# A two-block transformer kernel: four norms cut into "all tiles but the last" and "the last", their evictions shared by two engines

## The edit

Each of the four norms takes its tiles in two parts: all but the last, and the last. ACT takes a square root for each part. DVE scales the rows of each part, with a reciprocal for each. PE transposes the first part into the four banks of the ring before the last tile is there, then adds the last tile's transposes and goes on with the other four banks. DVE evicts the even column blocks, ACT the odd ones (`Identity` with scale and bias). In layer 0's retrieval stage ACT takes the squares of tiles 0 and 1 for the next norm after tiles 1 and 2, and DVE scales tiles 0 to 2 before it adds the last tile to x.

```diff
             def norm_transposes(g0, base, n):
 
+                pe.wait_ge(xn_ready, base + n - 1)
+                for j in range(RING):
+                    claim(g0 + j)
+                    for t in range(n - 1):
+                        transpose(bank(g0 + j)[:, t * P:(t + 1) * P], xn[:, t, j * P:(j + 1) * P])
                 pe.wait_ge(xn_ready, base + n)
                 for j in range(DC):
-                    claim(g0 + j)
-                    for t in range(n):
+                    if j >= RING:
+                        claim(g0 + j)
+                    for t in range(n - 1 if j < RING else 0, n):
                         last = transpose(bank(g0 + j)[:, t * P:(t + 1) * P], xn[:, t, j * P:(j + 1) * P])
                     last.then_inc(ring_full[(g0 + j) % RING], 1)
...
-            def norm(tiles, before, buf):
+            def squares(a, b, before, buf):
 
                 last = 0
-                for t in range(tiles):
+                for t in range(a, b):
                     if before is not None:
                         act.wait_ge(x_new, before + t + 1)
                     if last and buf is not None:
                         need(last)
                     last = did(A(xn[:, t, :] if buf is None else buf, x[:, t, :], ACT.Square,
                                  accum_out=ss[:, t:t + 1]))
-                need(last)
-                A(ss[:, 4:4 + tiles], ss[:, 0:tiles], ACT.Sqrt, scale=1.0 / D, bias=K("eps")).then_inc(std_ready, 1)
+                return last
+
+            def norm(g0, tiles, before, buf, l, which, ahead=0):
+
+                for a, b in ((ahead, tiles - 1), (tiles - 1, tiles)):
+                    need(squares(a, b, before, buf))
+                    a = 0 if b < tiles else a
+                    A(ss[:, 4 + a:4 + b], ss[:, a:b], ACT.Sqrt, scale=1.0 / D, bias=K("eps")).then_inc(std_ready, 1)
+                for j in range(1, DC, 2):
+                    g = g0 + j
+                    filled(act, g)
+                    for st in range(tiles // 2):
+                        ins = A(hT[:, j, st * SEQ:(st + 1) * SEQ], bank(g)[:, st * SEQ:(st + 1) * SEQ], ACT.Identity,
+                                scale=amod[:, l, which, j, st:st + 1],
+                                bias=mod[:, l, 3 * which * DC + j, st:st + 1])
+                    ins.then_inc(ring_free[g % RING], 1)
...
-                norm(4, XNEW["exp", 0] - 4 if l else None, None)
+                norm(s.norm1, 4, XNEW["exp", 0] - 4 if l else None, None, l, 0, ahead=2 if l else 0)
...
-                norm(n, XNEW["out", l] - n, mtmp[:, :, :].rearrange("p b t -> p (b t)"))
+                norm(s.norm2, n, XNEW["out", l] - n, mtmp[:, :, :].rearrange("p b t -> p (b t)"), l, 1)
...
                     head_pairs(act, t, n, weights)
+                    if l == 0 and 1 <= t < n - 1:
+                        squares(t - 1, t, XNEW["exp", 0] - 4, None)
...
-            def norm(g0, tiles, l, which):
-
-                dve.wait_ge(std_ready, STD[("norm1", "norm2")[which], l])
-                v = did(V.reciprocal(rstd[:, 0:tiles], ss[:, 4:4 + tiles]))
+            def norm_rows(a, b, l, which):
+
+                dve.wait_ge(std_ready, STD[("norm1", "norm2")[which], l] + (a > 0))
+                v = did(V.reciprocal(rstd[:, a:b], ss[:, 4 + a:4 + b]))
                 need(v)
-                for t in range(tiles):
+                for t in range(a, b):
                     V.tensor_scalar(xn[:, t, :], x[:, t, :], rstd[:, t:t + 1], None, ALU.mult)\
                         .then_inc(xn_ready, 1)
-                for j in range(DC):
+
+            def norm_columns(g0, tiles, l, which):
+                for j in range(0, DC, 2):
                     g = g0 + j
                     filled(dve, g)
                     for st in range(tiles // 2):
...
-                v = scales(l, 0)
-                need(v)
-                norm(s.norm1, 4, l, 0)
+                if l == 0:
+                    need(scales(l, 0))
+                    norm_rows(0, 3, l, 0)
+                norm_rows(3, 4, l, 0)
+                norm_columns(s.norm1, 4, l, 0)
...
                 for t in range(n):
                     add_to_x(s.out + t, t, xtmp[:, t % 2, :])
-                norm(s.norm2, n, l, 1)
+                norm_rows(0, n - 1, l, 1)
+                norm_rows(n - 1, n, l, 1)
+                norm_columns(s.norm2, n, l, 1)
...
                         dve.wait_ge(x_new, XNEW["out", l] + t)
+                if l == 0:
+                    norm_rows(0, n - 1, 1, 0)
                 add_to_x(s.exp + n - 1, n - 1, ytmp)
```

More of the change, by code:

```diff
@@ L578, in build @@
             for k in ("norm1", "lat", "heads", "conv", "norm2"):
-                STD[k, l] = n_std.take() + 1
+                STD[k, l] = n_std.take(2 if k in ("norm1", "norm2") else 1) + 1
         for i in range(4):
```

## What the kernel has to compute

```python
def rmsnorm(x, g):
    y = xf * lax.rsqrt(jnp.mean(xf * xf, axis=-1, keepdims=True) + EPS)
    return (y * g.astype(jnp.float32)).astype(x.dtype)

def modulate(h, shift, scale):
    return h * (1.0 + scale[:, None, :]) + shift[:, None, :]

def peer_ffn(h, w_query, sub_keys, u_tab, v_tab):
    ...
        q = (hc @ w_query).reshape(PEER_CHUNK, PEER_HEADS, 2, D_KEY // 2)
        ...
        u = jnp.take(u_tab, eid, axis=0)
        act = jax.nn.gelu(jnp.einsum('chkd,cd->chk', u, hc)) * gate
        v = jnp.take(v_tab, eid, axis=0)
        return jnp.einsum('chk,chkd->cd', act, v)
...
    for i in range(DEPTH):
        ...
        x, ctx = mixer_sublayer(x, ctx, (sh1, sc1, gt1), (csh1, csc1, cgt1), lp, rope, update_ctx)
        x = x + gt2[:, None, :] * peer_ffn(modulate(rmsnorm(x, g_norm2[i]), sh2, sc2), ...)
        if update_ctx:
            ctx = ctx + cgt2[:, None, :] * peer_ffn(modulate(rmsnorm(ctx, g_norm2[i]), csh2, csc2), ...)
```

## Where the time went without the edit

| | before |
|---|---|
| median of 3 runs | 3757.06 us |
| lowest and highest run | 3748.95, 3757.89 us |
| profiled execution's own time, and its span | 3757.15 us, 3755.3 us |
| mean granted TensorE clock, of full speed | 0.969 |
| busy: PE, DVE, POOL, ACT | 82%, 57%, 29%, 26% |
| DMA read from HBM over the span | 276 GB/s |
| chain that ended last: PE, DMA, DVE, issue | 42%, 33%, 9%, 8% |
| layer 0 norm1: first row of `xn` starts, evictions end | 45.07, 56.34 us |
| layer 0 norm2: the same | 565.84, 577.13 us |
| layer 1 norm1: the same | 1933.16, 1944.63 us |
| layer 1 norm2: the same | 2226.76, 2232.68 us |

### Profiler output for the unedited kernel

One profiled execution on the slowest core, in us unless ns is written; L12 is line 12 of the kernel. 1 busy time (PEld: TensorE's weight loads), 2 busy tenths in 40 slices (PEclk: granted clock), 3 DMA queues, 4 the chain that ended last, 5 costly groups with the idle time before them and its releaser, 6 DMA issues.

```text
span 3755.3 us, 34521 instructions
## 1 busy us (share of the span) xinstructions
PE 3069.3 (82%) x9132; PEld 1642.0 (44%) x9132; DVE 2133.7 (57%) x4928; ACT 984.9 (26%) x2897; POOL 1098.3 (29%) x848
## 2 busy tenths in 40 slices
PE   7689998777777777777777997777777889987998
PEld 5354444222322322232244863223222657764675
DVE  5887824677667767677657126766765422213323
ACT  1240002333333333333323112433332310023101
POOL 0200001555555555555511004555555000000000
PEclk9899999999999999999998999999999999998999
DMA  6125523999999999999941339999999324341343
GB/s 250 67 85 206 214 85 152 422 422 422 422 421 422 419 422 422 422 419 422 422 182 45 113 119 377 422 422 422 422 422 421 149 106 155 143 157 39 135 151 112
DMA packets 133023, 1037.42 MB, mean 276 GB/s; under 512 B 14768, under 2 KB 14896, under 8 KB 16304
## 3 DMA queue, kind: packets, MB, share of 16 engines
q0 software_dynamic: 110592, 805.36, 51.6%
q1 hardware_dynamic: 22320, 230.70, 16.3%
HBM read 1034.94 MB, written 1.05 MB: 276 GB/s over the span
## 4 chain that ended last, share of the span: by engine, by line
PE 42%; DMA 33%; DVE 9%; issue 8%; ACT 4%; POOL 2%; POOLq 0%; ACTq 0%; DVEq 0%; SPq 0%
DMA hT_b<-in_uv_tab,arena 28%; PE ring L1100 9%; PE ring L927 7%; PE wide L1017 6%; PE wide L945 5%; PE wide L1112 4%; DMA arena<-in_uv_tab,arena 4%; PE ring L1054 3%; PE ring L932 2%; POOL hT_b L1541 2%; PE ring L973 2%; DVE arena L1620 2%; DVE arena L1705 1%; PE ring L735 1%; ACT arena L1366 1%
## 5 line engine op out<-in xcount | busy, mean ns | idle before, releaser
L1017 PE MATMUL wide<-arena 128*128 128x512 f32 x2304 | 1074.6, 610 | 351.8 <-ACT arena L1366 351.8
L1541 POOL DMA_INDIRECT arena<-in_uv_tab,arena x576 | 779.3, 1353 | 648.2 <-PE wide L1017 556.7
L1975 DVE CUSTOM_DVE_ANT_0 arena<-arena,xn 128x1024 f32<-128x1024 f32 x576 | 704.0, 1224 | 383.9 <-DMA arena<-in_uv_tab,arena 371.4
L1017 PEld LDWEIGHTS wide<-arena 128*128 128x128 f32 x2304 | 418.1, 191 | 980.0 <-ACT arena L1366 558.7
L1017 PE MATMUL wide<-hT_b,arena 128*128 128x512 f32 x768 | 358.4, 610 | 119.5 <-ACT arena L1366 119.5
L1357 ACT ACTIVATE arena<-arena 128x2 f32<-128x2 f32 x384 | 78.7, 205 | 1226.1 <-DVE arena L1975 1226.1
L1100 PE MATMUL ring<-hT_b,wbuf 128*128 128x256 f32 x1536 | 343.7, 383 | 2.4 <-ACT hT_b L1378 2.4
L1541 POOL DMA_INDIRECT hT_b<-in_uv_tab,arena x192 | 260.0, 1354 | 227.2 <-PE wide L1017 178.5
L1100 PEld LDWEIGHTS ring<-hT_b,wbuf 128*128 128x128 f32 x1536 | 295.2, 192 | 62.0 <-issue 23.2
L1975 DVE CUSTOM_DVE_ANT_0 hT_b<-hT_b,xn 128x1024 f32<-128x1024 f32 x192 | 234.9, 1224 | 147.3 <-DMA hT_b<-in_uv_tab,arena 147.3
L1017 PEld LDWEIGHTS wide<-hT_b,arena 128*128 128x128 f32 x768 | 139.3, 191 | 337.9 <-ACT arena L1366 197.7
(11 more groups left out here) (268 smaller groups left out, 3056.1 us busy)
## 6 DMA issues: line engine op xcount, KB each, us to landing
wbuf<-in_w_ffn SPq DMA_DIRECT2D x48, 1536.0 KB, 6.3
wbuf<-in_w_mod_rows SPq DMA_DIRECT2D x44, 1024.0 KB, 5.1
wbuf<-in_w_m SPq DMA_DIRECT2D x16, 2048.0 KB, 8.2
arena<-in_uv_tab,arena POOLq DMA_INDIRECT x576, 12.5
wbuf<-in_w_out SPq DMA_DIRECT2D x4, 2048.0 KB, 7.6
wbuf<-in_w_query SPq DMA_DIRECT2D x4, 2048.0 KB, 7.7
wbuf<-in_lru_in SPq DMA_DIRECT2D x4, 2048.0 KB, 11.7
wbuf<-in_w_a SPq DMA_DIRECT2D x4, 1344.0 KB, 12.0
```

The costliest lines, as they stand in the source:

```text
L1017: last = mm(wbank(g)[:, h * 512:(h + 1) * 512], dg[:, k % SLOTS, :], uv[k % SLOTS][:, D + h * 512:D + (h + 1) * 512], start=False, stop=False,
L1541: nc.gpsimd.indirect_dma_start(uv[k % SLOTS], None, w["uv_tab"], bass.IndirectOffsetOnAxis(ap=ixf[:, par, k:k + 1], axis=0))\
L1975: V.tensor_tensor_reduce(u, u, xn[:, t, :], 1.0, 0.0, ALU.mult, ALU.add, dots[:, par, k:k + 1]).then_inc(dot_done, 1)
```

## A guess before measuring

The prediction took serial DVE and ACT work at the norms, with PE idle, as the bound. Savings of 4.4, 2.2, 6 and 3.2 us made 15.8, less 1 to 2 us: from 3757 us to 3743 us, between 3735 and 3751.

## Measured

Change in run time: -0.28%.

In one comparison the changed kernel took 3744.38 us (median of 7 runs, 3737.17 to 3748.79) against 3753.32 us before (7 runs, 3748.95 to 3757.89): a ratio of 0.9972, 95% interval 0.9962 to 0.9983, so 10.5 us faster, between 6.4 and 14.3. A later comparison of the same two kernels gave 0.9971 (0.9960 to 0.9981). The profiled run of after took 3739.54 us.

A forecast was written before the change was run, and what follows sets the result against it.

The forecast's parts named there:

- the 2.2 us of layer 0 norm1: At layer 0's first norm: saves 2.2 us the same way as layer 0 norm2; its table load does not move ahead.
- All four norms lie on the chain, so what one saves reaches the end.: At each norm PE idles while waits run through DVE and ACT; savings there sum to 15.8 us.
- PE's transposes set the pace once two engines evict: Behind each norm's last row: remaining transposes take 3.3 to 4.6 us plus about half a microsecond, replacing 1.1 + 7.34 us.
- Layer 0 norm2, 4.4 us: At layer 0's second norm: PE transposes all 32 from about 565.1 us, ending near 572.7 instead of 577.1: 4.4 us.
- Layer 1 norm1, 6 us net of a delayed update: Layer 1's first norm: early rows delay the update about 1.2 us; evictions end near 1938, not 1944.6: 6 us net.
- Layer 1 norm2, 3.2 us: Layer 1's second norm: trades 3.72 us of evictions for transposes, loses table load and one row: saves 3.2 us.
- The squares between the retrieval tiles, 1 to 2 us taken off: In retrieval: two squares delay ACT about 1.1 us each, mostly covered by gathers' 12.5 us; 1 to 2 us deducted.
- The way to the other side, a clock that falls and stays low behind the norms: PE's clock falls at transposes, staying low into 20.6 us of query matmuls and the like: 3768 us; slower given 0.03.

## Afterwards

### Why the prediction was right, and where it was wrong

It was right on the direction and near in size: 3743 us forecast, 3744.4 measured, and a ratio of 0.9972 (0.9962 to 0.9983). Part of that nearness is luck. The forecast started from 3757 us, the median of the first three runs, where seven runs give 3753.3; of the 14 us of saving forecast, the comparison shows 10.5, between 6.4 and 14.3. The measured 0.28% falls just within the "within 0.3%" that got a chance of 0.27, not "faster by over 0.3%", which got 0.70; the interval reaches over both. And errors of the sum cancelled: most of the 2.2 us of layer 0 norm1 got lost, while the clock added 1.7 us behind layer 0 norm2.

The main cause of the measured outcome is that PE stands idle, or at half clock, for less time at three of the four norms. The change has two halves, the split of each norm's tiles into all but the last and the last, and the sharing of its evictions by DVE and ACT. By the traces, from the end of the last update of x (in layer 1 norm1 from the start of the last dot product) to the first query matmul or, in layer 1 norm1, the first matmul behind the norm, it was 23.2, 25.6 and 14.5 us before and 16.8, 20.2 and 11.5 after, 14.8 us in all; a second trace of the same kernel showed 14.3. Both halves are needed. With the evictions shared and nothing else, the three stretches were 4.5 us shorter and the ratio was 0.9976 (0.9966 to 0.9987). With the split and nothing else they were 8.3 us shorter and the ratio was 0.9983 (0.9973 to 0.9993).

Point by point:

- "All four norms lie on the chain, so what one saves reaches the end." This step failed. The 2.2 us expected of layer 0 norm1 did not get past DVE's next work, which began only 0.9 us earlier (55.44 instead of 56.34 us). DVE was done with it 2.0 us earlier (54.3 instead of 56.3 us) and the matmul behind it began 1.6 us earlier (55.1 instead of 56.7 us), but DVE then went on to products with modulation weights whose load landed only at 55.42 us, and met three more waits of 4.2 to 4.7 us for more of them. Its convolution began 0.9 us earlier (90.5 instead of 91.4), and the last update ahead of the next norm at 561.5 instead of 561.6. With this norm put back as before and all else changed, the convolution began at 90.9 us, within the 90.5 to 92.1 of three traces with it changed, and the kernel took 3739.6 us, where the whole change took 3746.0 in the same comparison. The chain of waits before did run through this norm, but DVE's waits for weights stood behind it there too, 4.75, 3.91 and 4.85 us long.
- PE's transposes set the pace once two engines evict. Right at the first banks: with the sharing alone, in layer 0 norm2, a bank was filled every 0.85 us and both evicting engines waited for it. With the whole change it is only half the truth, as PE waits for the ring too. In layer 1 norm1 the forecast had 3.8 to 5.1 us behind the last row, and it took 6.1 (1926.34 to 1932.49): the four banks were full after four transposes, and the other 16 (3.64 us) began only when the first bank had been evicted (1.00 us).
- Layer 0 norm2, 4.4 us. The norm itself gave 4.7 us. The term was undersized as the clock was left out of it: the 32 transposes behind it took 3.69 us at a granted clock of 1.00, before 5.35 us at 0.72. Together 6.4 us. The 3.69 us came back in all six traces with shared evictions. With the split alone, DVE's 7.34 us of evictions came back and those 32 transposes took 6.54 us.
- Layer 1 norm1, 6 us net of a delayed update. It gave 5.4 us, and the update was delayed by 0.9 us, not 1.2.
- Layer 1 norm2, 3.2 us. It gave 3.0.
- The squares between the retrieval tiles, 1 to 2 us taken off. Over-sized: from the first query matmul to the end of the last dot product it was 1334.4 us with them, 1334.6 before, and 1334.8 with only them and the rows ahead taken out again. ACT waits for DVE there and has the time. What they and the rows ahead brought was small as well: 1.4 us in their norm, which the times don't resolve.
- The way to the other side, a clock that falls and stays low behind the norms: the opposite was seen. The granted clock from the last update to the query matmuls of layer 0 was 0.71 before and 0.80 after, and the first 17 us of query matmuls behind it ran at 1.00 in both.

What stays open is the last few microseconds. The 14.8 us of the traces lie just beyond the first interval (6.4 to 14.3 us) and inside the second (7.1 to 15.0 by 3756.9 us). The profiled runs aren't a fair measure of it: their spans differ by 17.6 us, of which some 4 are in the second block, which the change doesn't touch (829.3 us before and 825.3 after, behind the last retrieval matmul; in six other traces of these kernels it was 823.3 to 829.9). The part up to the last update ahead of layer 0 norm2 scatters as much: 562.8 us before, 562.7 and 560.5 with the whole change, and 567.1 in a kernel that is the same up to there. Between the three stretches, the two retrievals and layer 1's mixer took 2300.4 us before and 2301.8 and 2301.5 with the whole change, 2299.5 to 2301.3 in the other five traces. So there the change gives back 1.4 us at most, which is no more than the scatter. Three kernels that differ from the whole change by one detail and whose stretches were 14.6 to 15.0 us shorter had ratios of 0.9960 to 0.9964, some 13.5 to 15 us. Nor is it settled why the kernel with only the sharing gained more by its times (9.0 us, 4.9 to 12.8) than in the three stretches (4.5 us), nor why 16 transposes behind layer 1 norm2 met the higher clock in three of the eight traces.

### What to carry to other kernels

Where a norm takes its tiles one by one, what costs is the serial work behind the last tile: move ahead what the last tile doesn't need (a table load, a root, the other rows), and then let a second engine evict, until the transposes set the pace; either half alone gave 30% or 56% of the 14.8 us, clock effects included. Before a saving is summed, look a few steps on along the chain: if the next thing is a load that isn't issued or landed earlier, as behind layer 0's first norm, the saving ends there. A small change of this kind is judged by the stretches in the traces, with the time of the whole program for the sign.

### What the runs showed of the hardware that was not expected

The scatter of a run goes roughly with its mean granted clock: 37 runs of the kernel before range from 3749.7 us at 0.972 to 3761.6 us at 0.966, and the ten at 0.969 from 3754.3 to 3760.8 us. Single dips can be seen: in the trace of the whole change the clock was 0.84 from 237 to 248 us, inside layer 0's attention, where a second trace of the same kernel shows 1.00. The first was 1.1 us ahead of the kernel before at 190 us and 0.1 us ahead at 280; the second was 2.2 and 2.3 us ahead.

ACT's eviction with two column operands (128x256, PSUM to SBUF) took 0.48 us each back to back (four in 1.93 us), as much as DVE's 0.46 to 0.48 (16 in 7.34, four in 1.90 us). By the Trainium skill ("ScalarE: Activation LUTs", What ACT_TABLE_LOAD costs) an estimate is 186 + 0.833 x 256 + 2 x 93 - 93 = 492 ns; the trace agrees. The same section gives a table load as 1.28 us and a drain of 1.38 us with it. The load was 1.28 us here as well, but from the end of the squares (563.99 us) to the root behind the load (565.30 us) the kernel before shows 1.31 us in all, so no such drain was paid; the measurement decides.
